# Two blocks of attention and feed-forward: value products moved, rotary partners copied by DMA, one wide product, a key rotated earlier

### What does this kernel compute?

```python
# SWA: 16 query heads, 4 key heads, 128-token blocks, each sees itself and the block before
s = einsum('bnikgd,bnjkd->bnkgij', qb, kb) * D ** -0.5      # masked
p = exp(s - m); denom = sum(p) + exp(sink - m)
o = einsum('bnkgij,bnjkd->bnikgd', p / denom, vb)

def apply_rope(x, cos, sin):                 # second block: heads of 64, halves of 32
    x1, x2 = split(x, 2, axis=-1)
    return concatenate([x1 * cos - x2 * sin, x2 * cos + x1 * sin], axis=-1)

# differential attention, 8 heads of two maps
a = softmax(q1 k1) - lam * softmax(q2 k2);  o = a @ v

# sparse attention: an index of 8 heads picks the keys
ki = apply_rope(rms_norm(ki, idx_k_norm));  qi = apply_rope(qi)
score = sum_h relu(qi_h ki * 64 ** -0.5) * wi_h             # then top_k, then attention

# feed-forward
u = h @ w_up; c = conv3(u); g, val = split(c, 2);  out = (silu(g) * val) @ w_down
```

### Which lines change?

It has five parts. In SWA the value products of a slot come behind the slot's dense part instead of ahead of it. In the differential attention the partner of queries and keys is copied by four DMAs of 32 partitions each, started by ScalarE's queue, into a new buffer, and the sign moves into the sine table; the sparse attention and the index keep the matmul. The second down product takes 512 columns (the 16 leading tokens are left out, as before) in one matmul in place of twice 256. In the index the key is rotated third in place of last, and the index weights are taken out of PSUM before the last rotation. The first two weight units of the sparse attention are split while the last values are made, in place of at its own start, and sit at other places of the buffer.

```diff
-            rot2[b + d + 32, m] = -1
+            rot2[b + d + 32, m] = 1
@@ constants
+    sin2 = np.where(d < 32, -1, 1).astype(np.float32)[:, None] * sin2
@@ swa, tensor engine
                         if q == 0:
                             rot(s, 0), rot(s, 1)
-                            if s:
-                                pv(s - 1, 2)
...
                         if q >= 2:
                             scores(s, q - 2)
+                        linear(chunk)
+                        if q == 0 and s:
+                            pv(s - 1, 2), trans(s - 1, 3)
                         if q >= 4:
                             pv(s, q - 4)
-                        linear(chunk)
-                        if q == 0 and s:
-                            trans(s - 1, 3)
                         if q == 1 and s:
                             pv(s - 1, 3)
                         if q >= 3:
@@ pairs (diff is the differential attention)
+        turned = sb("turned", [P, 2, T2]) if diff else None
+        s_turned = [k.sem(f"{name}_turned{q}") for q in range(2)] if diff else ()
@@ tensor engine
                     if n == 0:
+                        if diff:
+                            wait(pe, sem["masked"], 10 * s)
                         pe.wait_ge(sem["rope"], 2 * s + 2)
...
-                            if att:
-                                rot(s, 0), rot(s, 1)
@@ scalar
+                        if diff:
+                            wait(act, s_turned[u], 64 * i)
+                        else:
+                            wait(act, sem["rot"], 2 * i - 1 + u if not isinstance(i, int) or i else 0)
...
+                def turn(i, u):
+                    act.wait_ge(sem["lin_free"], NP * i + 2 * u + 2)
+                    wait(act, sem["rope"], 2 * i - 1 + u if not isinstance(i, int) or i else 0)
+                    for r in range(0, P, 32):
+                        act.dma_start(turned[r ^ 32:(r ^ 32) + 32, u, :], raw[r:r + 32, u, :]).then_inc(s_turned[u], 16)
...
                                 k.high(act, st, st.after(i, j // 2, st.depth))
+                                if diff and j < 4:
+                                    turn(i, j // 2)
...
-                k.high_first(act, st)
+                if diff:
+                    k.high_first(act, st)
@@ vector
+                        if diff:
+                            dve.wait_ge(s_turned[q], 64 * s + 64)
+                            do(v.tensor_tensor(t2, turned[:, q, :], sin, ALU.mult))
+                        else:
+                            dve.wait_ge(sem["rot"], 2 * s + q + 1)
+                            do(v.tensor_tensor(both(t2), ps[:, 4 - 2 * q:6 - 2 * q, 0:HALF], both(sin), ALU.mult))
@@ index
+    turns = [0, 1, 4, 2, 3]
...
-                if j + 2 < 8:
-                    k.high(act, vst, divmod(j + 2, 4))
+                k.high(act, *((vst, divmod(j + 2, 4)) if j + 2 < 8 else (nxt, (0, j - 6))))
...
-        for j, u in enumerate([0, 1, 2, 3, 4]):
+        for j, u in enumerate(turns):
+            if j == 4:
+                evict(wiT, 5)
...
-        evict(wiT, 5)
@@ build
+        S["dsa"].slots = [2 * 2 * KT * P, 0]
...
-        ffn(1, normed, None, TAIL, [(META, SEQ // 2), (META + SEQ // 2, SEQ // 2)], META)
+        ffn(1, normed, None, TAIL, [(META, SEQ)], META)
```

More of the change, by code:

```diff
@@ L1791, in rot @@
                         wait(pe, sem["masked"], 10 * s)
-                    elif not diff:
+                    else:
                         wait(pe, sem["o"], 5 * s)
@@ L1934, in evict @@
                     if u < 2:
-                        wait(act, sem["rot"], 2 * i - 1 + u if not isinstance(i, int) or i else 0)
+                        if diff:
+                            wait(act, s_turned[u], 64 * i)
+                        else:
+                            wait(act, sem["rot"], 2 * i - 1 + u if not isinstance(i, int) or i else 0)
                         wait(act, sem["cos"], 2 * i - 1 + u if not isinstance(i, int) or i else 0)
@@ L2074, in step @@
                     for q in range(2):
-                        dve.wait_ge(sem["rot"], 2 * s + q + 1)
-                        do(v.tensor_tensor(both(t2), ps[:, 4 - 2 * q:6 - 2 * q, 0:HALF], both(sin), ALU.mult))
+                        if diff:
+                            dve.wait_ge(s_turned[q], 64 * s + 64)
+                            do(v.tensor_tensor(t2, turned[:, q, :], sin, ALU.mult))
+                        else:
+                            dve.wait_ge(sem["rot"], 2 * s + q + 1)
+                            do(v.tensor_tensor(both(t2), ps[:, 4 - 2 * q:6 - 2 * q, 0:HALF], both(sin), ALU.mult))
                         v.tensor_tensor(rop[:, q, :], t1[:, q, :], t2, ALU.add).then_inc(sem["rope"], 1)
@@ L2185, in pe_program, with rotate @@
     def pe_program(pe):
-        def rotate(j):
+        def rotate(i):
+            j = turns[i]
             if j == 4:
@@ L2191, in rotate @@
                 pe.wait_ge(s_free, 2 * order.index(j) + 2)
-            wait(pe, s_rope, j)
+            wait(pe, s_rope, i)
             for b in range(2):
```

### Where does the old version spend its time?

One profiled execution on the slowest core, in us unless ns is written; L12 is line 12 of the kernel. 1 busy time (PEld: TensorE's weight loads), 2 busy tenths in 40 slices (PEclk: granted clock), 3 DMA queues, 4 the chain that ended last, 5 costly groups with the idle time before them and its releaser, 6 DMA issues. The chain is left out here.

```text
span 2344.6 us, 40889 instructions
## 1 busy us (share of the span) xinstructions
PE 2160.0 (92%) x15019; PEld 1904.4 (81%) x15019; DVE 1461.8 (62%) x3057; ACT 1020.6 (44%) x1887; POOL 47.8 (2%) x37
## 2 busy tenths in 40 slices
PE   5999996988887799998999999989899889999998
PEld 3777775766666688877999999977777679999997
DVE  6778876456555677765566663359566656666522
ACT  4555554334444455554444432324455444443322
POOL 1000000000000000000000000112100000000000
PEclk8999997989998899998999999979999889999998
DMA  5533321343111211112233333411111123333330
GB/s 123 141 106 100 94 72 48 96 90 67 33 37 45 61 48 49 49 36 63 82 90 91 91 104 97 89 32 40 48 37 45 36 64 91 89 89 92 107 97 36
DMA packets 353416, 170.30 MB, mean 73 GB/s; under 512 B 59711, under 2 KB 351400, under 8 KB 353320
## 3 DMA queue, kind: packets, MB, share of 16 engines
q1 hardware_dynamic: 352680, 168.19, 26.2%
q0 software_dynamic: 640, 0.87, 0.3%
HBM read 166.58 MB, written 2.16 MB: 72 GB/s over the span
## 5 line engine op out<-in xcount | busy, mean ns | idle before, releaser
L300 PE MATMUL ps<-h_parts,parts 128*128 128x264 f32 (+3 forms) x8576 | 1313.9, 312 | 38.1 <-DVE h_parts L667 16.4
L300 PEld LDWEIGHTS ps<-h_parts,parts 128*128 128x128 f32 x8576 | 1177.2, 191 | 133.6 <-issue 43.2
L259 ACT ACTIVATE parts<-ring 128x1024 fp32r<-128x1024 f32 (+1 forms) x282 | 306.9, 1093 | 708.1 <-PE ps L300 478.9
L275 DVE TENSOR_TENSOR parts<-ring,parts 128x1024 fp32r<-128x1024 f32 (+1 forms) x266 | 336.7, 1270 | 181.4 <-ACT parts L259 179.8
L300 PE MATMUL ps<-wide_parts,parts 128*128 128x264 f32 (+3 forms) x1152 | 349.0, 303 | 0.0
L300 PE MATMUL ps<-up_hidden,parts 128*128 128x264 f32 (+1 forms) x1408 | 253.8, 283 | 1.7 <-PEq L2424 1.7
L300 PEld LDWEIGHTS ps<-wide_parts,parts 128*128 128x128 f32 x1152 | 219.4, 190 | 8.8
L300 PEld LDWEIGHTS ps<-up_hidden,parts 128*128 128x128 f32 x1408 | 216.9, 188 | 2.1 <-issue 2.1
L2407 DVE TENSOR_TENSOR up_u<-ps,norm_rstd 128x264 f32<-128x264 f32 (+2 forms) x176 | 74.9, 426 | 160.6 <-PE ps L300 153.2
L2678 DVE TENSOR_TENSOR res<-ps,res 128x264 f32<-128x264 f32 (+2 forms) x64 | 27.2, 429 | 99.2 <-PE ps L300 92.8
L300 PE MATMUL ps<-gated_high,parts 128*128 128x512 f32 x256 | 81.8, 400 | 3.4 <-DVE wide_parts L1224 3.4
(11 more groups left out here) (308 smaller groups left out, 2408.4 us busy)
## 6 DMA issues: line engine op xcount, KB each, us to landing
ring<-in_ffn_w_up SPq DMA_DIRECT2D x88, 512.0 KB, 3.8
ring<-in_ssm_w_in SPq DMA_DIRECT2D x48, 512.0 KB, 4.1
ring<-in_ffn_w_down SPq DMA_DIRECT2D x32, 704.0 KB, 4.6
ring<-in_da_w_qkv SPq DMA_DIRECT2D x24, 512.0 KB, 3.8
ring<-in_dsa_w_in SPq DMA_DIRECT2D x24, 512.0 KB, 3.8
ring<-in_att_w_in SPq DMA_DIRECT2D x40, 256.0 KB, 3.7
ssm_prefix<-prefix_rows SPq DMA_DIRECT2D x32, 256.0 KB, 4.0
ring<-in_ssm_w_out SPq DMA_DIRECT2D x16, 512.0 KB, 4.1
```

The source lines that it names most:

```text
L259: self.nc.scalar.activation(self.part(st, u, 0), self.slot(x, st.kt), ACT.Copy).then_inc(self.w_high, 1)
L275: self.nc.vector.tensor_tensor(self.part(st, u, 1), self.slot(u % st.ring, st.kt), self.part(st, u, 0).bitcast(F32), ALU.subtract).then_in ...
L300: m = self.nc.tensor.matmul(out, w[:, n], b, start=start and f == j == 0, stop=stop and f == st.kt - 1 and j == 2)
```

### How long did it take before?

| what | value |
|---|---|
| median of 3 runs | 2344.64 us (2343.29 to 2345.02) |
| the profiled execution's own time | 2347.38 us |
| its span in the profile | 2344.6 us |
| TensorE matmuls busy | 2160.0 us (92%) |
| VectorE busy | 1461.8 us (62%) |
| ScalarE busy | 1020.6 us (44%) |
| GpSimd busy | 47.8 us (2%) |
| mean granted TensorE clock | 0.946 of full speed |
| 940 to 1000 us (differential attention) | TensorE 59.67 us busy, VectorE 42.55, ScalarE 34.72 |
| 700 to 760 us (end of SWA and what follows) | TensorE 47.22 us busy, clock 0.83 |
| 2240 to 2280 us (second down product) | 341 matmuls, TensorE 40.00 us busy, clock 1.00 |

### What happened to the run time?

New time over old: 0.9845, so faster.

The kernel takes 2308.02 us (median of 4 runs, 2304.20 to 2312.99) against 2344.83 us: a ratio of 0.9845 with a 95% interval of 0.9823 to 0.9867, or 36.8 us less. The profiled execution of the change (2305.82 us) has a span of 2304.0 us, 40.6 us less than the one of before (2347.38 us); the two traces lie 3.8 us further apart than the medians.

| stretch, from first matmul to first matmul | before us | after us | change us |
|---|---|---|---|
| start to the first dense matmul of SWA | 514.15 | 515.68 | +1.5 |
| SWA | 219.30 | 192.64 | -26.7 |
| SWA's output product | 59.09 | 59.52 | +0.4 |
| differential attention | 283.56 | 280.60 | -3.0 |
| its product and the first feed-forward, to the index's first rotation | 456.70 | 456.67 | 0.0 |

What follows compares the result with a forecast made beforehand. The prediction took the tensor engine, busy or waiting in its own order, to bound four of five places; SWA 13, differential attention 14, index and sparse head 7 and second down product 1.5 sum to 35.5 us, so 2309 us, range 2292 to 2328.

Steps and rivals of the forecast that it cites:

- Its rule: SWA: a wait shrinks by at most the dense part ahead, the stage's last two stay; 10 of 25.1 us gone.
- The clock term: SWA: 3 us won by a clock that falls less, beside the 10 us of waiting.
- The term: Differential attention: 17.9 us of rotation matmuls leave a 99% busy tensor engine, VectorE takes back 4, leaving 14 us.
- the step that the copies cost nothing because they land early: Differential attention: copies start a slot ahead, so they were expected to land behind other work.
- The strongest way to slower: Differential attention: copies queue behind 512 KB weight loads, eight heads wait some 6 us each, 48 us, 2357 us; slower 0.05.
- the 9.1 us of two waits: Index and sparse attention's head: key's norm 4.0 us and GpSimd's first split weights 5.1 us mostly go; 7 us counted.

### Why the total was right and two of its terms were not

The forecast was 2309 us and the time is 2308.02 us, but that it fits so closely is luck. In the traces SWA gained 26.7 us where 13 were forecast, the differential attention 3.0 where 14 were forecast, and the sparse attention 4.5 where none were. The errors cancelled.

**Main cause: value products behind the dense part in SWA.** Of the 36.8 us that the change gains, most is this: made alone it gave 2324.45 us against 2347.12, 22.7 us less. The forecast had 13 us, 10 of waiting and 3 of clock. Its rule was right: a wait shrinks by at most the dense part that now runs ahead of it, and the two waits at the stage's end stay. The step that failed is the size: it let the softmax chain on VectorE and ScalarE take back most of the waits, but that chain goes on while the dense matmuls run. In the slots with 18 dense matmuls, which take 4.4 us, the four waits of 3.35 and 2.79 us vanish, and so does one of 1.15 us; the wait of 6.13 us leaves 3.15 behind 12 matmuls (3.05 us), the one of 2.01 us leaves 0.40 behind six (1.66 us), and the two at the end stay. The waits for the transposed probabilities fell from 25.1 to 7.4 us, so 17.7 us went and not 10.

The clock term is less settled. With this part alone the stage's matmuls were busy 179.98 us in place of 182.86, 2.9 us less, as forecast; in the trace of the whole change, with the same order in this stage, they were busy 173.12 us, 9.7 us less. After some waits the granted clock stood at the lower of its two levels, 1.2 of 2.4 GHz, for part of the next matmuls: 18 of them took 6.54 us behind a wait of 3.35 us, at a granted clock of 0.64 on average, but 4.44 us behind another wait of the same length. Which waits bring it down was not tested.

The Trainium skill says on its page "Perfetto Trace Analysis", section Matmul Optimizations, that matmuls should run back to back since the engine's power follows its use. Both busy times agree in direction.

**Partners by DMA in the differential attention.** The forecast took 17.9 us of matmul time out of a busy engine and let VectorE take back 4. The term was 14 us; the stage gained 3.0 us in the trace of the change, and the part alone gained 6.7 us by the medians. First, the size taken out was itself smaller. 17.9 us is half of the rotation's time in two stages, but in this one it was busy 15.56 us, and TensorE's busy time fell by 1.90 us a head (30.81 to 28.91 us), 15.2 us in eight heads. The stage was also not 99% busy: that was read from its middle, and over the whole stage TensorE was busy 92% (260.28 of 283.56 us). Second, the step that the copies cost nothing because they land early was wrong in another way than feared. They do land in time. But ScalarE starts them, at 0.61 us each and eight a head, and stands at its queue meanwhile with outputs and exponentials waiting. With GpSimd starting the same copies the stage took 273.4 us in place of 280.1, just as it did with the copies left out, so ScalarE's starting costs 6.7 us of the stage; by the medians the kernel gained 10.9 us in place of 6.7. Third, some 5 us more (15.2 less the 283.6 - 273.4 = 10.2 us that the stage gains with the copies left out) stay with TensorE as idle time: 0.62 us a head in place of 0.15, most of it in front of the last transposes for VectorE's last normalisation, and the first head gains nothing. It fits a chain on VectorE, from the last masking through the normalisation to the rope, that takes as long as a head allows. This is argued: with VectorE's weight split put behind the normalisation the wait moved from the last transposes to the first scores and the kernel took 2346.43 us in place of 2340.42, but no run made that chain shorter.

The Trainium skill, in "DMA: Bandwidth & Descriptors", section Issuing engines are not separate DMA queues, says that starting DMAs from several engines saves only the sequencer's time and that this is usually small beside the DMA. Here it was not: four copies held ScalarE's queue for 2.44 us, and a copy took 2.8 us from issue to landing.

**The strongest way to slower**, copies queueing behind the weight loads for 6 us a head, did not come: the copies took 2.8 us to landing in the median, beside loads of 512 KB in the same stage. No run shows the 6 us.

**Index and the head of the sparse attention.** The forecast was 7 us of the 9.1 us of two waits. The index stretch gave 5.7 us: the waits of 4.04 us for the key's norm and 2.51 us for the index weights went, but one of 3.33 us for VectorE's rope came in front of the last rotation and one of 0.76 us in front of the first scores; the 5.05 us wait for GpSimd's split became 1.49 us. The 4.5 us in the sparse attention itself were not forecast at all. Most of them lie in its tail, where the same matmuls ran at a higher granted clock (0.72 against 0.50); why is open. Without the parts of SWA and the differential attention, the changes to the index, the sparse attention's first weight units and the second down product gave 15.2 us together, more than their stages show (11.5 us).

**The second down product** was sized right: 174 matmuls of 512 columns fill 40 us, 229.9 ns each, against 2 x 117.3 = 234.6 ns for two of 256, and the stretch is 1.6 us shorter where 1.5 were forecast.

The parts made alone gain 22.7 + 6.7 + 15.2 = 44.6 us, more than the 36.8 us of all together. Much of this is the base: the same kernel before had a median of 2344.83 us beside the whole change and of 2347.12 and 2347.79 us beside the parts, and against 2344.83 the three gains would be 20.4 + 4.4 + 12.2 = 37.0 us. The runs of the change spread over 8.8 us, and stages with the same program order differ by up to 5.5 us between kernels through the clock alone, so neither sum is closer than that.

### What carries over to other kernels?

Where an engine runs its program in order, put work that is ready ahead of work whose operand is still on its way: a wait shrinks by the length of that work. The clock that can fall after a wait may come on top, but do not count on it: here it gave 2.9 us in one trace and 9.7 in another, beside 17 to 18 us of idle time. Apply the rule to each wait by itself, and do not take a round share of their sum. Before you take matmuls out of a full engine, look at what else a head waits for; here a quarter of a head's gain (0.47 of 1.90 us) came back as idle time in front of VectorE's work. A DMA that lands in time still costs the engine that starts it, so start it from an engine with nothing to do.

### What did the runs show of the hardware?

- Starting a DMA of 32 partitions of 2112 bytes took ScalarE's queue 0.61 us, and ScalarE's own instructions stood behind such starts for 23.0 us in 12 waits between 830 and 1010 us, the longest 3.0 us; started by GpSimd, the same 64 copies cost the stage nothing that could be seen (273.44 against 273.37 us).
- The granted clock makes the same stage vary between kernels. SWA in the same program order had 18.18 and 19.52 us of idle time but took 198.16 and 192.64 us, at a mean clock of 0.93 and 0.98. The differential attention, unchanged, took 283.56 us in the kernel before and 287.24 us in the one with only SWA changed, at 0.95 and 0.92.
- Two waits of the same length, 3.35 us, in the same stage and trace: behind one 18 matmuls of 512 columns took 4.44 us, behind the other 6.54 us.
